# A transformer step on eight Trainium2 cores: the second feed-forward product taken in fp32 instead of in scaled fp16 halves

## The chip, the cores and the metric

One program runs on all 8 cores of one Trainium2 chip. Each core computes its own 264 of the 2112 tokens from the input to the output, with no exchange between cores. The metric is the device time of the slowest core in microseconds (us). Five engines run their own instruction lists and meet at semaphores: TensorE (PE, with its weight loads as PEld), VectorE (DVE), ScalarE (ACT), GpSimd (POOL) and SyncE (SP), whose list here is only waits and the start of transfers.

## What is computed

The change touches the feed-forward part of the reference, after attention:

```python
D_MODEL = 1024; D_FF = 2816          # 22 blocks of 128, 11 pairs of blocks
hp = hp + swiglu(rms_norm(hp, norm_ffn_g[l]), w_gate[l], w_up[l], w_down[l])

def swiglu(h, w_gate, w_up, w_down):
    g = jnp.einsum('bsd,df->bsf', h, w_gate)
    u = jnp.einsum('bsd,df->bsf', h, w_up)
    return jnp.einsum('bsf,fd->bsd', jax.nn.silu(g) * u, w_down)
```

Everything is fp32 in and out. The first product is the two lines with `w_gate` and `w_up`, the second is the one with `w_down`.

## The kernel before, in words

`phase_output_ffn` is the last of three phases. It computes the output projection, the norm of the residual, and then the feed-forward part, in 11 **pairs** of 128 hidden rows each. `H` (residualT) holds the residual as 8 blocks (d) of 128 x 264.

An fp32 matrix product is made of three fp16 products: each operand is scaled and split into a high and a low fp16 part, and high x high, high x low and low x high are added in PSUM. For a pair i:

- SP loads the gate and up weights (`F[n]`, 2 MB) and then the down weights (`DW[n]`, 1 MB) into buffers n = i % 3 (HOLD = 3). SP's list goes pair by pair: gate, up, down of pair i, then gate, up, down of pair i + 1 (`load_pair`, L2184 to L2199). From pair 3 on, gate and up wait until the low parts of pair i - 3 are made, and down waits for `d_lo`, the low part of the down weights of pair i - 3.
- DVE takes the largest magnitude of the weights in three reductions of 2048 elements a partition (`pair_max`, parts 0 and 1 over gate and up, part 2 over down; L2321). `pair_scales` makes powers of two from them: the exponents (L2330, L2334) are turned on PE (`turn_max`, L157), reduced (L160), put on a diagonal (`max_diagonal`, L163), spread over all partitions by PE (`spread_max`, L166), and then some 18 tiny instructions make the fields, the scales and `gain_scaled` (L2346 to L2383).
- ACT makes the high parts (L2524). For k below `DVE_K[i]` (5 of 8) DVE makes the low part straight from fp32 (`split_lo`, L2392); for the others ACT first scales in place (L2514) and POOL subtracts (L2219).
- ACT scales the down weights (L2530) and makes their high part (L2540), and POOL their low part (`down_lo`, L2225).
- PE makes `gate_up` of the pair in two halves f, 96 fp16 products of 128 x 264 (L2662 to L2664). ACT takes silu (L2546), DVE multiplies (`act_mul`, L2400), ACT and POOL split the activation (L2552, L2229).
- PE makes `down`: for each of 8 blocks d, 6 fp16 products into one of 4 PSUM banks (L2681 to L2683), and DVE adds the block to the residual (`add`, L2406).

The order is written out by hand, in a loop i that is staggered between engines. In step i, PE makes gate_up of pair i and then down of pair i - 1, with `turn_max(i + 2)` after block d = 0 of down and `spread_max(i + 2)` after d = 3. DVE begins step i with part 0 of `pair_max` of pair i + 2, then makes the low parts of pair i + 1, `act_mul(i, 0)`, the other reductions of pair i + 2, the exponents, `act_mul(i, 1)`, and then the 8 adds of pair i - 1 with the rest of `pair_scales(i + 2)` between them. `y_ok` counts the finished blocks of down over all pairs, `h_ok` the adds. All engines run their lists strictly in order, so a wait holds up all that stands behind it.

## Time and profile before

| | |
|---|---|
| time, median of 3 runs | 809.21 us (806.88 to 830.24) |
| profiled execution, its own time | 811.6 us |
| its span (slowest core, core 6) | 809.8 us |
| spans of the 8 cores | 789.6 to 809.8 us |
| busy: PE, DVE, ACT, POOL | 636.5, 555.5, 410.4, 221.0 us |
| mean granted TensorE clock, die 0 and die 1 | 0.919 and 0.905 |
| loop over pairs, from the first gate_up product to the end | 568.8 to 809.8 us |

Times are microseconds of one core's trace from its first instruction. A busy share over the span mixes three phases that have different limits, so the stretch from 500 us on is what has to be read here. In a line of a timeline the first number is the start, the second the duration, then engine, source line, operation, what is written and what is read, and in square brackets the idle time of the engine just before and what ended it. The granted clock is a share of TensorE's full speed of 2.4 GHz: 1.00 is 2.4 GHz and 0.50 is 1.2 GHz.

### The profile page before, as it was taken

Reading aid. Unit: us, or ns where it says so; the run is one execution under the profiler, and the core shown is the slowest. Engines: PE = TensorE matmul, PEld = TensorE weight load, DVE = VectorE, ACT = ScalarE, POOL = GpSimd, SP = SyncE. Lnnn points to the kernel's source line nnn. Section 1 sums busy time; section 2 is a strip of 40 time slices with the busy share of each in tenths; the row PEclk is TensorE's granted clock in tenths of the full one; section 3 lists DMA queues with packets and bytes.
Section 4 is the critical chain, followed back from the end, with each engine's and each line's share of the span. In section 5 each row is a group of like instructions: output and inputs, shape, how many; then the busy total and the mean of one; then the engine's idle time right before and its main releaser. Section 6 shows DMA issues by size and latency. Waiting matters only on the chain. (4 is left out here: it accounts for less than half of the span.)

```text
span 809.8 us, 12712 instructions; the slowest of 8 cores (789.6 to 809.8 us)
## 1 busy us (share of the span) xinstructions
PE 636.5 (79%) x4946; PEld 427.7 (53%) x4946; DVE 555.5 (69%) x1107; ACT 410.4 (51%) x641; POOL 221.0 (27%) x240
## 2 busy tenths in 40 slices
PE   1397798986988999996877785494858788888895
PEld 1143444543544444443656675374547666666785
DVE  2996953565664433235488984978799999999634
ACT  3344834556565443422246785625865555555511
POOL 1011051111111112111032345606344444444430
PEclk9999899998998888886579999588889999999997
DMA  8842001102412312004101000925444444440001
GB/s 260 259 131 70 29 10 46 56 7 57 99 30 74 89 37 72 11 14 104 63 1 54 1 2 2 278 88 150 162 156 156 157 156 156 157 157 1 2 1 54
DMA packets 45941, 69.02 MB, mean 85 GB/s; under 512 B 4020, under 2 KB 33172, under 8 KB 45882
## 3 DMA queue, kind: packets, MB, share of 16 engines
...
q8 instruction: 39, 0.64, 0.3%
...
## 5 line engine op out<-in xcount | busy, mean ns | idle before, releaser
L1265 PE MATMUL z_ps<-w_in_hi_lo,normT_hi 128*128 128x512 f16 (+1 forms) x352 | 141.9, 403 | 11.8 <-issue 4.5
L1266 PE MATMUL z_ps<-w_in_hi_lo,normT_hi 128*128 128x512 f16 (+1 forms) x352 | 141.3, 401 | 0.0
L1267 PE MATMUL z_ps<-w_in_hi_lo,normT_lo 128*128 128x512 f16 (+1 forms) x352 | 140.9, 400 | 0.0
L2662 PE MATMUL gate_up_ps<-ffn_inT_hi,w_in_hi_lo 128*128 128x264 f16 x352 | 98.5, 280 | 3.2 <-DVE ffn_inT_lo L2307 1.8
L2663 PE MATMUL gate_up_ps<-ffn_inT_lo,w_in_hi_lo 128*128 128x264 f16 x352 | 98.6, 280 | 0.0
L2664 PE MATMUL gate_up_ps<-ffn_inT_hi,w_in_hi_lo 128*128 128x264 f16 x352 | 98.5, 280 | 0.0
L1265 PEld LDWEIGHTS z_ps<-w_in_hi_lo,normT_hi 128*128 128x128 f16 x352 | 36.7, 104 | 55.6 <-issue 29.4
L2219 POOL TENSOR_TENSOR w_in_hi_lo<-gate_up,w_in_hi_lo 128x512 f16<-128x512 f32 x31 | 35.1, 1158 | 102.4 <-ACT w_in_hi_lo L2524 102.4
L1267 PEld LDWEIGHTS z_ps<-w_in_hi_lo,normT_lo 128*128 128x128 f16 x352 | 36.9, 105 | 45.3 <-issue 23.1
L591 DVE SCALAR_TENSOR_TENSOR norm_hi_lo<-x_tile,row_stats,norm_hi_lo 128x1024 f16<-128x1024 f32 x18 | 23.1, 1283 | 50.7 <-ACT norm_hi_lo L968 50.7
L1266 PEld LDWEIGHTS z_ps<-w_in_hi_lo,normT_hi 128*128 128x128 f16 x352 | 36.8, 105 | 38.4 <-issue 19.3
L535 POOL TENSOR_TENSOR z_keys_values<-z_keys_values,rotated_part 128x512 f32<-128x512 f32 x17 | 23.7, 1393 | 117.0 <-DVE rotated_part L630 117.0
L2681 PE MATMUL y_ps<-act_hi,w_in_hi_lo 128*128 128x264 f16 x176 | 49.4, 281 | 0.0
L2683 PE MATMUL y_ps<-act_hi,w_in_hi_lo 128*128 128x264 f16 x176 | 49.3, 280 | 0.0
L2682 PE MATMUL y_ps<-act_lo,w_in_hi_lo 128*128 128x264 f16 x176 | 49.3, 280 | 0.0
L2406 DVE SCALAR_TENSOR_TENSOR residualT<-y_ps,pair_scales,residualT 128x264 f32<-128x264 f32 x88 | 42.0, 486 | 10.0 <-PE y_ps L2683 10.0
L2524 ACT ACTIVATE w_in_hi_lo<-gate_up,gain_scaled 128x512 f16<-128x512 f32 x33 | 21.0, 710 | 53.2 <-DVE gain_scaled L2383 53.2
L1902 ACT ACTIVATE dp_hi_full<-ds_ps,scales 128x512 f16<-128x512 f32 x48 | 33.0, 688 | 25.2 <-PE do_ps L2013 23.8
L1656 POOL TENSOR_TENSOR dp_lo_full<-dp_full,dp_hi_full 128x512 f16<-128x512 f32 x24 | 29.9, 1252 | 55.0 <-ACT dp_full L1902 55.0
L2662 PEld LDWEIGHTS gate_up_ps<-ffn_inT_hi,w_in_hi_lo 128*128 128x128 f16 x352 | 34.7, 99 | 12.0 <-issue 4.8
L1212 PE MATMUL turn_ps<-identity,norm_hi_lo 128*128 128x128 f16 x288 | 23.2, 237 | 22.5 <-ACT norm_hi_lo L968 17.4
L1944 PE MATMUL dmax_ps<-keys_values,dqT_hi_hi 128*128 128x512 f16 (+3 forms) x88 | 27.4, 374 | 16.3 <-DVE drow_max_parts L1707 5.2
...
## 6 DMA issues: line engine op xcount, KB each, us to landing
...
gate_up<-in_w_gate SPq DMA_DIRECT2D x8, 1024.0 KB, 7.2
gate_up<-in_w_up SPq DMA_DIRECT2D x8, 1024.0 KB, 10.4
down<-in_w_down SPq DMA_DIRECT2D x8, 1024.0 KB, 8.4
keys_values<-in_w_in SPq DMA_DIRECT2D x6, 1024.0 KB, 12.4
w_in_hi_lo<-in_w_out SPq DMA_DIRECT2D x4, 1024.0 KB, 8.8
w_out_hi_lo<-in_w_gate SPq DMA_DIRECT2D x3, 1024.0 KB, 6.7
w_out_hi_lo<-in_w_up SPq DMA_DIRECT2D x3, 1024.0 KB, 9.4
```

Of the source, the lines that this page charges most:

```text
L1265: nc.tensor.matmul(out, xh, wh, start=kc == 0, stop=False)
L1266: nc.tensor.matmul(out, xh, wl, start=False, stop=False)
L1267: last = nc.tensor.matmul(out, xl, wh, start=False, stop=kc == KC - 1)
L1902: last = nc.scalar.activation(dst[u.buf][rows, 0:u.cols], SP[u.k % NS][rows, 0:u.cols], ACT.Exp, scale=SC[rows, S_SCD:S_SCD + 1])
L2219: nc.gpsimd.tensor_tensor(FL[i % 2][:, k, :].rearrange("p (w n) -> p w n", w=2), F[i % HOLD][:, k, :, :], FH[i % 2][:, k, :].rearrange("p ...
L2406: nc.vector.scalar_tensor_tensor(H[:, d, :], YP[y % YB][:, 0:NTOK], ps(i, F_YI), H[:, d, :], ALU.mult, ALU.add).then_inc(h_ok, 1)
L2662: nc.tensor.matmul(out, FH[x][:, k, c], nh, start=k == 0, stop=False)
L2663: nc.tensor.matmul(out, FH[x][:, k, c], nl, start=False, stop=False)
L2664: last = nc.tensor.matmul(out, FL[x][:, k, c], nh, start=False, stop=k == KC - 1)
L2681: nc.tensor.matmul(out, DH[n][:, f, dc(d)], AH[x][:, f, :], start=f == 0, stop=False)
L2682: nc.tensor.matmul(out, DH[n][:, f, dc(d)], AL[x][:, f, :], start=False, stop=False)
L2683: last = nc.tensor.matmul(out, DL[n][:, f, dc(d)], AH[x][:, f, :], start=False, stop=f == 1)
```

## The change

The second product is taken in fp32 on TensorE, straight from the loaded down weights and the fp32 activation: 2 instructions a block in the source in place of 6. What fed the fp16 form goes: part 2 of `pair_max`, the down and activation fields of the scales, `down_scaled`, `down_hi`, `down_lo`, `act_hi`, `act_lo`. `AF` becomes double-buffered with both halves in a buffer. DVE makes four low parts a pair instead of five, POOL four instead of three. The low part whose count `d_lo` released a down buffer is gone, so the load into `DW[n]` waits for `y_ok`, that is, until PE has finished all 8 blocks of down of pair i - 3.

```diff
@@ -2084,12 +2084,12 @@
 
 
 PAIRS = FF // (2 * P)
-(F_G, F_ACT, F_D, F_CU, F_GI, F_YI) = range(6)
-LEVELS = 16
+F_G, F_GI = range(2)
+LEVELS = 14
 LOCAL, TURNED = 2, 4
 YB = 4
 
-DVE_K = [0, 3] + [5] * (PAIRS - 2)
+DVE_K = [0, 3] + [4] * (PAIRS - 2)
 DVE_BEFORE = [sum(DVE_K[:i]) for i in range(PAIRS + 1)]
 POOL_BEFORE = [KC * i - n for i, n in enumerate(DVE_BEFORE)]
...
 
-        for n in range(HOLD):
-            for m, B in enumerate((DH, DL)):
-                B.append(WHL[:, (4 * n + 2 * m) * D:(4 * n + 2 * m + 2) * D].rearrange("p (f n) -> p f n", f=2))
-        AH, AL = ([g.sb(f"act_{h}{n}", [P, 2, NTOK], f16, ctx) for n in range(2)] for h in ("hi", "lo"))
-        SI, AF = ([g.sb(f"{m}{n}", [P, NTOK], f32, ctx) for n in range(2)] for m in ("silu", "act"))
-        PS = g.sb("pair_scales", [P, PAIRS, 6], f32, ctx)
+        SI = [g.sb(f"silu{n}", [P, NTOK], f32, ctx) for n in range(2)]
+        AF = [g.sb(f"act{n}", [P, 2, NTOK], f32, ctx) for n in range(2)]
+        PS = g.sb("pair_scales", [P, PAIRS, 2], f32, ctx)
         GS = [g.sb(f"gain_scaled{n}", [P, KC], f32, ctx) for n in range(2)]
-        ML = g.sb("pair_max", [P, 2, 3], f32, ctx)
-        FE = g.sb("pair_fields", [P, 9], f32, ctx)
-        FI = g.sb("pair_fields_int", [P, 6], i32, ctx)
+        ML = g.sb("pair_max", [P, 2, 2], f32, ctx)
+        FE = g.sb("pair_fields", [P, 5], f32, ctx)
+        FI = g.sb("pair_fields_int", [P, 2], i32, ctx)
         GP = [[g.ps(f"gate_up_ps{f}{w}", [P, 512], f32, ctx) for w in range(2)] for f in range(2)]
         YP = [g.ps(f"y_ps{n}", [P, 512], f32, ctx) for n in range(YB)]
...
-        third_across = Across(g, 3, turned(YP[0]), spread(YP[1]))
+        turned, spread = (lambda v: v[:, 0:P // 2].bitcast(f16)), (lambda v: v[:, P:P + 2])
+        first_across = Across(g, 2, turned(GP[1][1]), spread(GP[1][1]))
+        later_across = Across(g, 2, turned(GP[0][0]), spread(GP[0][1]))
+        third_across = Across(g, 2, turned(YP[0]), spread(YP[1]))
         across = lambda i: first_across if i < 2 else third_across if i == 2 else later_across
...
@@ -2195,7 +2192,7 @@
                     for w in range(2):
                         sp.dma_start(F[n][:, :, w, :], src[w][:, :, i * 2 * P:(i + 1) * 2 * P]).then_inc(gu_in[n], 16)
                     if i >= HOLD:
-                        sp.wait_ge(d_lo, i - HOLD + 1)
+                        sp.wait_ge(y_ok, KC * (i - HOLD + 1))
                     sp.dma_start(DW[n], down_rows[:, i, :, :]).then_inc(d_in[n], 16)
...
@@ -2241,14 +2229,9 @@
                 for k in range(DVE_K[0], KC):
                     split_lo(0, k)
                 rstd(0)
-                down_lo(0)
-                for i in range(PAIRS):
-                    for k in range(DVE_K[i + 1], KC) if i + 1 < PAIRS else ():
-                        split_lo(i + 1, k)
-                    act_lo(i, 0)
-                    if i + 1 < PAIRS:
-                        down_lo(i + 1)
-                    act_lo(i, 1)
+                for i in range(1, PAIRS):
+                    for k in range(DVE_K[i], KC):
+                        split_lo(i, k)
                 rstd(1)
 
...
@@ -2313,11 +2296,7 @@
                         return
                     if part == 0:
                         dve.wait_ge(gu_in[n], 32 * (i // HOLD + 1))
-                    if part == 2:
-                        dve.wait_ge(d_in[n], 16 * (i // HOLD + 1))
-                        v = DW[n].rearrange("p f n -> p (f n)")
-                    else:
-                        v = F[n][:, part * KC // 2:(part + 1) * KC // 2, :, :].rearrange("p k w n -> p (k w n)")
+                    v = F[n][:, part * KC // 2:(part + 1) * KC // 2, :, :].rearrange("p k w n -> p (k w n)")
                     nc.vector.tensor_reduce(ML[:, i % 2, part:part + 1], v, AX.X, ALU.max, apply_absolute_value=True).then_inc(ml_step, 1)
...
@@ -2326,12 +2305,12 @@
                         return
                     v = nc.vector
                     if n == 0:
-                        dve.wait_ge(ml_step, 3 * (i + 1))
-                        v.tensor_scalar(FI[:, 0:3], ML[:, i % 2, :].bitcast(i32), 23, None, ALU.arith_shift_right).then_inc(ex_step, 1)
+                        dve.wait_ge(ml_step, 2 * (i + 1))
+                        v.tensor_scalar(FI[:, 0:2], ML[:, i % 2, :].bitcast(i32), 23, None, ALU.arith_shift_right).then_inc(ex_step, 1)
                         return
                     if n == 1:
                         dve.wait_ge(ex_step, 2 * i + 1)
-                        v.tensor_copy(g.EXPS[:, 0:3], FI[:, 0:3]).then_inc(w_max, 1)
+                        v.tensor_copy(g.EXPS[:, 0:2], FI[:, 0:2]).then_inc(w_max, 1)
...
@@ -2351,31 +2330,21 @@
                     else:
                         dve.wait_ge(step, (LEVELS - 6) * i + n - 2)
                     if n == 2:
-                        v.tensor_tensor(fe(8), fe(5), fe(6), ALU.max)
-                        last = v.tensor_scalar(fe(7), fe(7), 30.0, 220.0, ALU.max, ALU.min)
+                        last = v.tensor_tensor(fe(4), fe(2), fe(3), ALU.max)
                     elif n == 3:
-                        last = v.tensor_scalar(fe(8), fe(8), 30.0, 220.0, ALU.max, ALU.min)
+                        last = v.tensor_scalar(fe(4), fe(4), 30.0, 220.0, ALU.max, ALU.min)
                     elif n == 4:
-                        last = v.tensor_tensor(fe(8), fe(8), col(S_EG), ALU.add)
+                        last = v.tensor_scalar(fe(4), fe(4), col(S_EG), None, ALU.add)
                     elif n == 5:
-                        v.tensor_scalar(fe(F_G), fe(8), -1.0, 393.0, ALU.mult, ALU.add)
-                        v.tensor_scalar(fe(F_ACT), fe(8), -2.0, 626.0, ALU.mult, ALU.add)
-                        last = v.tensor_scalar(fe(F_D), fe(7), -1.0, 266.0, ALU.mult, ALU.add)
+                        last = v.tensor_scalar(fe(F_G), fe(4), -1.0, 393.0, ALU.mult, ALU.add)
                     elif n == 6:
-                        last = v.tensor_scalar(FE[:, 0:3], FE[:, 0:3], 1.0, 254.0, ALU.max, ALU.min)
+                        last = v.tensor_scalar(fe(F_G), fe(F_G), 1.0, 254.0, ALU.max, ALU.min)
                     elif n == 7:
-
-                        v.tensor_scalar(fe(F_GI), fe(F_G), 245.0, -246.0, ALU.min, ALU.add)
-                        last = v.scalar_tensor_tensor(fe(F_YI), fe(F_D), -381.0, fe(F_ACT), ALU.add, ALU.add)
+                        v.tensor_copy(FI[:, F_G:F_G + 1], fe(F_G))
+                        last = v.tensor_scalar(fe(F_GI), fe(F_G), 245.0, -246.0, ALU.min, ALU.add)
                     elif n == 8:
-                        v.scalar_tensor_tensor(fe(F_CU), fe(F_ACT), -127.0, fe(F_GI), ALU.add, ALU.subtract)
-                        last = v.tensor_scalar(fe(F_YI), fe(F_YI), -254.0, -1.0, ALU.max, ALU.min)
+                        last = v.tensor_scalar(FI[:, F_GI:F_GI + 1], fe(F_GI), -1.0, None, ALU.mult)
                     elif n == 9:
-                        last = v.tensor_scalar(fe(F_CU), fe(F_CU), 1.0, 254.0, ALU.max, ALU.min)
-                    elif n == 10:
-                        v.tensor_copy(FI[:, 0:4], FE[:, 0:4])
-                        last = v.tensor_scalar(FI[:, 4:6], FE[:, 4:6], -1.0, None, ALU.mult)
-                    elif n == 11:
                         last = v.tensor_scalar(PS[:, i, :].bitcast(i32), FI[:, :], 23, None, ALU.arith_shift_left)
                     else:
                         if i > 1:
@@ -2394,16 +2363,16 @@
                                                    ALU.mult, ALU.subtract).then_inc(gu_lo, 1)
 
                 def act_mul(i, f):
-                    if i:
-                        dve.wait_ge(al_ok[f], i)
+                    if i > 1 and f == 0:
+                        dve.wait_ge(y_ok, KC * (i - 1))
                     dve.wait_ge(si_ok[f], i + 1)
-                    nc.vector.scalar_tensor_tensor(AF[f][:, :], GP[f][1][:, 0:NTOK], ps(i, F_CU), SI[f][:, :], ALU.mult, ALU.mult)\
+                    nc.vector.scalar_tensor_tensor(AF[i % 2][:, f, :], GP[f][1][:, 0:NTOK], ps(i, F_GI), SI[f][:, :], ALU.mult, ALU.mult)\
                         .then_inc(mul_ok[f], 1)
 
                 def add(i, d):
                     y = KC * i + d
                     dve.wait_ge(y_ok, y + 1)
-                    nc.vector.scalar_tensor_tensor(H[:, d, :], YP[y % YB][:, 0:NTOK], ps(i, F_YI), H[:, d, :],
+                    nc.vector.scalar_tensor_tensor(H[:, d, :], YP[y % YB][:, 0:NTOK], 1.0, H[:, d, :],
...
-                    if d < 2:
-                        pair_max(0, d + 1)
+                    if d == 0:
+                        pair_max(0, 1)
...
-                    if d in (4, 5, 6):
+                    if d in (4, 5):
                         pair_max(1, d - 4)
...
                     pair_max(i + 2, 1)
-                    pair_max(i + 2, 2)
                     for n in range(LOCAL):
                         pair_scales(i + 2, n)
                     act_mul(i, 1)
...
@@ -2580,13 +2525,7 @@
                     silu(i, 0)
                     for k in range(DVE_K[i + 1], KC) if more else ():
                         split_hi(i + 1, k)
-                    act_hi(i, 0)
-                    if more:
-                        down_scaled(i + 1)
                     silu(i, 1)
-                    if more:
-                        down_hi(i + 1)
-                    act_hi(i, 1)
...
@@ -2669,18 +2608,16 @@
                     if y == 0:
                         pe.wait_ge(w_read, 3)
                     if d == 0:
-                        pe.wait_ge(d_lo, i + 1)
+                        pe.wait_ge(d_in[n], 16 * (i // HOLD + 1))
                         for f in range(2):
-                            pe.wait_ge(al_ok[f], i + 1)
+                            pe.wait_ge(mul_ok[f], i + 1)
                         if i == 0:
                             pe.wait_ge(ho_ok, KC)
                     if y >= YB:
                         pe.wait_ge(h_ok, y - YB + 1)
                     out = YP[y % YB][:, 0:NTOK]
                     for f in range(2):
-                        nc.tensor.matmul(out, DH[n][:, f, dc(d)], AH[x][:, f, :], start=f == 0, stop=False)
-                        nc.tensor.matmul(out, DH[n][:, f, dc(d)], AL[x][:, f, :], start=False, stop=False)
-                        last = nc.tensor.matmul(out, DL[n][:, f, dc(d)], AH[x][:, f, :], start=False, stop=f == 1)
+                        last = nc.tensor.matmul(out, DW[n][:, f, dc(d)], AF[x][:, f, :], start=f == 0, stop=f == 1)
                     last.then_inc(y_ok, 1)
```

**SP's list**, the transfers of pairs 3, 4 and 5. The order tool names a semaphore by its first use in the program: before, `p1_dq_hi` is the count of low parts of down weights and `p1_z,p1_v_lo` the counts of low parts of gate and up weights. Before:

```order
L2199 DMA down<-in_w_down 128x2x1024 [waits p1_dq_hi]
L2196 DMA gate_up<-in_w_gate 128x8x256 [waits p1_z,p1_v_lo]
L2196 DMA gate_up<-in_w_up 128x8x256
L2199 DMA down<-in_w_down 128x2x1024 [waits p1_dq_hi]
L2196 DMA w_out_hi_lo<-in_w_gate 128x8x256 [waits p1_z,p1_v_lo]
L2196 DMA w_out_hi_lo<-in_w_up 128x8x256
```

In the changed kernel, where `p1_v_lo` is the count of finished blocks of down (`y_ok`):

```order
L2196 DMA down<-in_w_down 128x2x1024 [waits p1_v_lo]
L2193 DMA gate_up<-in_w_gate 128x8x256 [waits p1_z,p1_v_hi]
L2193 DMA gate_up<-in_w_up 128x8x256
L2196 DMA down<-in_w_down 128x2x1024 [waits p1_v_lo]
L2193 DMA w_out_hi_lo<-in_w_gate 128x8x256 [waits p1_z,p1_v_hi]
L2193 DMA w_out_hi_lo<-in_w_up 128x8x256
```

The order of the transfers is the same; the semaphore that down waits for is another, and the gate and up weights of the next pair stand behind that wait.

**DVE's list**, from the start of a step i of the loop. Before:

```order
L2321 TENSOR_REDUCE pair_max<-gate_up 128x1 [waits p1_window_init]
L2392 SCALAR_TENSOR_TENSOR w_in_hi_lo<-gate_up,gain_scaled,w_in_hi_lo 128x512 [waits p1_v_hi] x4
L2400 SCALAR_TENSOR_TENSOR act<-gate_up_ps,pair_scales,silu 128x264 [waits p1_wqT,p1_wkT_max_out]
L2321 TENSOR_REDUCE pair_max<-gate_up 128x1
L2321 TENSOR_REDUCE pair_max<-down 128x1 [waits p1_rs]
L2330 TENSOR_SCALAR pair_fields_int<-pair_max 128x3 [waits p1_const]
L2334 CAST max_exponents<-pair_fields_int 128x3 [waits p1_x_in0]
```

In the changed kernel:

```order
L2300 TENSOR_REDUCE pair_max<-gate_up 128x1 [waits p1_window_init]
L2361 SCALAR_TENSOR_TENSOR w_in_hi_lo<-gate_up,gain_scaled,w_in_hi_lo 128x512 [waits p1_k_hi,p1_k_lo]
L2361 SCALAR_TENSOR_TENSOR w_in_hi_lo<-gate_up,gain_scaled,w_in_hi_lo 128x512 [waits p1_k_lo] x3
L2369 SCALAR_TENSOR_TENSOR act<-gate_up_ps,pair_scales,silu 128x264 [waits p1_kT_out,p1_v_lo]
L2300 TENSOR_REDUCE pair_max<-gate_up 128x1
L2309 TENSOR_SCALAR pair_fields_int<-pair_max 128x2 [waits p1_const]
L2313 CAST max_exponents<-pair_fields_int 128x2 [waits p1_x_in0]
```

The step still begins with the reduction over newly loaded weights (`p1_window_init` is their arrival), one reduction and one low part fewer stand behind it.

**PE's list**, the second half of a step, in the changed kernel:

```order
L2603 MATMUL gate_up_ps<-ffn_inT_hi,w_in_hi_lo 128x264
L2620 MATMUL y_ps<-act,down 128x264 [waits p1_wqT,p1_wq_hi,p1_qT_out,p1_rs]
L2620 MATMUL y_ps<-act,down 128x264
L157 MATMUL gate_up_ps<-identity,max_exponents 128x128 [waits p1_qT_out,p1_rot_mul]
L2620 MATMUL y_ps<-act,down 128x264 [waits p1_wq_hi]
L2620 MATMUL y_ps<-act,down 128x264
```

The turn of the exponents (L157) keeps its place behind the first block of down, and seven blocks of down stand behind it.

## Rows read from the trace of the kernel before

**Rows 1.** The page: span, and busy time of each engine.
```profile
span 809.8 us, 12712 instructions; the slowest of 8 cores (789.6 to 809.8 us)
PE 636.5 (79%) x4946; PEld 427.7 (53%) x4946; DVE 555.5 (69%) x1107; ACT 410.4 (51%) x641; POOL 221.0 (27%) x240
```

**Rows 2.** Busy time by stretch, with its columns; the loop, then its end.
```profile
core 6: us, PE busy (x) PEld busy (x) DVE busy (x) ACT busy (x) POOL busy (x), PEclk, DMA share, GB/s
680.00:700.00 20.00, 16.18 (x144) 13.61 (x142) 19.23 (x40) 11.18 (x18) 8.74 (x6) 1.00 0.48 158
760.00:780.00 20.00, 20.00 (x180) 17.41 (x178) 8.42 (x16) 11.57 (x18) 8.75 (x6) 1.00 0.01 2
```

**Rows 3.** Timeline of DVE, one step of the loop.
```profile
657.12 2.28 DVE L2321 TENSOR_REDUCE pair_max<-gate_up 128x1 f32<-128x2048 f32 x1
659.31 3.39 DVE L2392 SCALAR_TENSOR_TENSOR w_in_hi_lo<-w_out_hi_lo,gain_scaled,w_in_hi_lo 128x512 f16<-128x512 f32 x5
...
663.13 2.27 DVE L2321 TENSOR_REDUCE pair_max<-gate_up 128x1 f32<-128x2048 f32 x1
665.32 2.27 DVE L2321 TENSOR_REDUCE pair_max<-down 128x1 f32<-128x2048 f32 x1
...
669.73 2.98 DVE L163 TENSOR_SCALAR max_diagonal<-identity,max_exponent_rows 128x3 f16<-128x3 f16 x1
...
677.56 2.28 DVE L2321 TENSOR_REDUCE pair_max<-gate_up 128x1 f32<-128x2048 f32 x1
```

**Rows 4.** Timeline of SP's queue, one pair, then DVE's first use of it.
```profile
666.70 0.37 SPq L2196 DMA_DIRECT2D w_out_hi_lo<-in_w_gate  x1
672.71 0.37 SPq L2199 DMA_DIRECT2D w_out_hi_lo<-in_w_down  x1
...
698.00 2.28 DVE L2321 TENSOR_REDUCE pair_max<-w_out_hi_lo 128x1 f32<-128x2048 f32 x1
```

**Rows 5.** DMA issues, 655 to 700 us: KB each, median us from issue to landing.
```profile
w_out_hi_lo<-in_w_down SPq DMA_DIRECT2D x1, 1024.0 KB, 7.5
```

**Rows 6.** The transfers of pair 2, issued together: first issue, landing of the last.
```profile
553.62 0.37 SPq L2196 DMA_DIRECT2D w_out_hi_lo<-in_w_gate  x1
...
554.66 2.50 SPq L2199 DMA_DIRECT2D w_out_hi_lo<-in_w_down  x1
...
w_out_hi_lo<-in_w_down SPq DMA_DIRECT2D x1, 1024.0 KB, 14.2
```

**Rows 7.** Timeline of PE, the turn of the exponents in a step.
```profile
668.06 0.23 PE L157 MATMUL gate_up_ps<-identity,max_exponents 128*128 128x128 f16 x1 [1.36 <-DVE max_exponents L2334]
```

**Rows 8.** Busy time by stretch: PE idle, and after it.
```profile
600.60:606.50 5.90, 0.00 (x1) 0.01 (x1) 5.81 (x7) 5.90 (x9) 4.03 (x4) 0.72 0.00 0
606.50:610.00 3.50, 3.50 (x17) 2.48 (x18) 2.56 (x5) 0.80 (x2) 2.94 (x1) 0.50 0.64 186
```

**Rows 9.** fp32 products: PE and PEld timelines, and the stretch at 802 us.
```profile
791.72 0.63 PE L2633 MATMUL gate_up_ps<-ones,squares 128*128 128x1 f32 x6
...
801.83 0.93 PEld L2641 LDWEIGHTS gate_up_ps<-rstd_diagonal,ones 128*128 128x128 f32 x4 [2.04 <-DVE rstd_diagonal L2295]
802.99 0.50 PEld L2641 LDWEIGHTS gate_up_ps<-rstd_diagonal,ones 8*128 8x128 f32 x2 [0.22 <-issue]
...
802.00:803.00 1.00, 1.00 (x5) 0.78 (x5) 0.00 (x0) 0.00 (x0) 0.00 (x0) 0.50 0.00 0
```

**Rows 10.** Timelines of DVE and POOL before the loop, and of DVE at the end.
```profile
560.96 4.41 DVE L2295 TENSOR_SCALAR rstd_diagonal<-identity,token_stats 128x128 f32<-128x128 f16 x3
561.25 4.10 POOL L2225 TENSOR_TENSOR w_in_hi_lo<-down,w_in_hi_lo 128x2048 f16<-128x2048 f32 x1 [1.36 <-ACT w_in_hi_lo L2540]
...
801.17 0.61 DVE L2295 TENSOR_SCALAR rstd_diagonal<-identity,token_stats 128x128 f32<-128x128 f16 x3 [0.96 <-POOL token_stats L2233]
```

**Rows 11.** Timeline of DVE: the last add of pair 0, and of pair 7.
```profile
614.98 0.48 DVE L2406 SCALAR_TENSOR_TENSOR residualT<-y_ps,pair_scales,residualT 128x264 f32<-128x264 f32 x1
...
758.34 0.48 DVE L2406 SCALAR_TENSOR_TENSOR residualT<-y_ps,pair_scales,residualT 128x264 f32<-128x264 f32 x1
```

42 lines of the change are left out of this document (6 added, 36 removed).

## The prediction, made before the changed kernel ran

> **What bounds the kernel now.** The page comes first [rows 1]: no engine is busy all the time, so the limit must be read by stretch. The change acts in the loop over 11 pairs. In its steady part the stretches show DVE busy 19.2 of 20 us and PE 16.2 of 20, at the full clock of 2.4 GHz [rows 2]: DVE bounds the steady steps. At the end, where no more weights are reduced, PE is busy 20.0 of 20 us. There 180 fp16 products start in 20 us, 0.111 us each, and PE is the bound.
>
> DVE's timeline gives the step: 677.56 - 657.12 = 20.4 us [rows 3]. Its first instruction is the reduction over the gate and up weights of pair i + 2. These have long landed: the transfer that starts at 666.70 is first read at 698.00, 31.3 us later [rows 4], and the pair has landed at 672.71 + 7.5 = 680.2 us [rows 4, 5]. So prefetch has 18 us to spare now.
>
> **What the change takes away.** A step of DVE loses one reduction (2.3 us), one low part (3.39 / 5 = 0.68) and about seven tiny instructions (about 1 us). The diagonal costs 2.98 us [rows 3] though it writes three columns: before the loop the same kind of wait shows, 4.41 us for three diagonals that take 0.61 us at the end, and it ends with POOL's low part of the down weights, 561.25 + 4.10 = 565.35 [rows 10]. That POOL work goes, so I take 0.25 us for the diagonal. DVE would come down to about 20.4 - 2.3 - 0.7 - 1.0 - 2.7 = 13.7 us of work a step. ACT loses four copies a pair and gains little; its chain to silu stays about as long as DVE's part ahead of `act_mul`.
>
> **What it adds on PE.** Down is 48 fp16 products a pair, 5.3 us. It becomes 16 fp32 products. A row of the profile shows each fp32 product as two instructions: 6 rows for the 3 of a square sum, 0.63 us [rows 9], so 0.10 us each with one column. With 128 columns at half clock, four take 802.99 - 801.83 = 1.16 us, 0.29 each, thus 0.145 us at full clock [rows 9]. Extending these two points to 264 columns gives 0.19; scaling the second by columns gives 0.30. The first counts a weight load that does not grow with columns, so I stay near it: 0.22 us an instruction, 0.44 a product, 0.88 a block, 7.0 us a pair. Ends kept: 0.19 and 0.30. PE then has 96 x 0.111 + 7.0 = 17.7 us a step.
> The Trainium skill says (FP8 and Floating Point Precision, TensorE Precision Notes) that true FP32 takes four passes through the array. As an estimate from that and the 0.111 us row, a product is 0.44 us, which sides with my value and not with the scaled row; by the scaled row the sum below would be 23 us higher. No run here shows a 264-column fp32 product yet.
>
> **What it moves: the load of the next pair.** The down buffer is now released by `y_ok`. The wait stands in SP's list ahead of gate and up of the following pair. Call T the moment when PE ends down of pair i - 1, at the end of step i. Only then may SP issue down of pair i + 2, and behind it gate and up of pair i + 3. But step i + 1 of DVE starts right there, and its first instruction reads gate and up of pair i + 3. The 31 us of prefetch become nothing. It happens for pairs 4 to 10, steps 2 to 8: seven times.
>
> How long is the load? In the loop the three transfers of a pair need 680.2 - 666.7 = 13.5 us from first issue to last landing [rows 4, 5]. With all three issued together, while other transfers followed, it was 554.66 + 14.2 - 553.62 = 15.2 us [rows 6]. I take 13.5, and keep 12.5 and 15.2.
>
> **The new step, from T = 0.** DVE idles until 13.5. Then reduction (2.2, start to start), four low parts and `act_mul` (663.13 - 659.31 = 3.8, less one low part: 3.1), second reduction 2.2 [rows 3]. From the start of the last reduction to the turn on PE the trace shows 668.06 - 665.32 = 2.7 us [rows 3, 7], which replaces that 2.2. Sum: 13.5 + 2.2 + 3.1 + 2.7 = 21.5 us until PE's turn of the exponents can run. PE has meanwhile made gate_up (to 10.7) and block 0 of down (to 11.6), and then stands at the turn with seven blocks behind it: 9.9 us idle. In the trace an idle stretch of 5.9 us brought the granted clock down, and it stayed at 0.50 for the next 3.5 us of full work [rows 8]. So after the turn (0.3) come 3.5 us at 1.2 GHz, in which two blocks pass (1.76 each), then five at 0.88 (4.4) and the end of the last product (0.3): 30.0 us. ACT's and POOL's splits lie inside DVE's idle time. The DVE adds keep up with PE.
> Against 20.5 us now, (758.34 - 614.98) / 7 [rows 11], seven steps cost 7 x 9.5 = 66.5 us more. Without the half clock a step would be 28.2.
>
> **Before and after these steps.** Before the loop the diagonals no longer wait for POOL, 4.41 - 0.61 = 3.8 us [rows 10]; two reductions and some tiny instructions (5.5 us) go ahead of them too, but there DVE waits for PE's output projection, so I count 1.7 of those: 5.5 us gained. Steps 0 and 1 have their weights early. They lose three reductions, tiny instructions and two waits for POOL, and pay 1.8 for fp32 and again half clock at the turn: about 5 us gained. So T of step 1 comes 10 us earlier. Behind step 8, PE is the bound. Three downs at 7.0 in place of 5.3 us: +5.
>
> **Sum.** +66.5 - 10 + 5 = +61.5, say 62 us. The profiled execution took 811.6 us, 2.4 us above the median of 809.2; the change should take its like to 873 and the median to **871 us**.
>
> **Rivals.**
> (1) *The loads are early enough.* If the wait for `y_ok` passed 14 us before DVE asks, as rows 4 might suggest with their 18 us to spare, PE would be the bound: 17.7 plus turn and spread, 18.1 us a step. Then 7 x (18.1 - 20.5) = -17, -10 and +5 give -22: **787 us**, faster. For it speaks how far prefetch runs now; against it, that the order of waits leaves no such freedom: DVE's step begins behind the add of the very block that releases SP. It decides from a landing at most 1 us after T.
> (2) *fp32 products do not overlap their weight loads.* Then an instruction costs the column time of two fp16 passes, 0.22, and its load besides. Four loads take 0.93 us at half clock, 0.23 each [rows 9], thus 0.12 at full clock if they follow the clock and 0.23 if not: 1.36 to 1.8 us a block. On the path lie 7 blocks in 7 steps and 24 at the end, 73 blocks, at 0.48 to 0.92 more: +35 to +67, **906 to 938 us**. The 0.145 us for 128 columns speaks against it.
> (3) *Stall as forecast, but the clock holds*, since PE idles only from 11.6 to 21.5: 7 x 1.8 = 13 us less, **858 us**. Rows 8 speak against it.
> (4) *A balance*: the burst lands in half the time, because all 16 queues are free when it starts. With 6 to 7 us the step is 23 us and the sum 1 to 2% above now. Rows 5 and 6 allow no such thing, with the queues full from start to end.
>
> **Numbers.** Forecast, the mechanism with its bounds: 0.82; rival (3) 0.05; (2) 0.04; (1) 0.05; (4) 0.04. A measurement of this kernel tells about 2% from no change. Faster by over 2%: 0.05 (rival 1). Within 2%: 0.04 (rival 4). Slower: 0.91. The range: load time 12.5 or 15.2 moves the sum by -7 or +12, fp32 at 0.19 or 0.30 an instruction by -9 or +23, the clock by -13 or, if low for twice as long, +12. Not all fall to one side; 848 to 902 us takes in two of the three low ends together or two of the high ones, and rival (3).
>
> **What the trace will show.** Right, if steps of DVE are about 30 us; if each of steps 2 to 8 has some 13 us of idle DVE ahead of the first reduction, ended by a DMA; if in SP's queue down, gate and up are issued together right behind the last block of down; if PE idles about 10 us ahead of L157, ended by DVE, with the clock at 0.50 around it; if blocks of down start 0.88 us apart at full clock; and if the diagonal takes about 0.25 us. It is wrong if gate and up are issued well before the last block of down ends, if DVE's step is near 18 us with PE full, or if a block takes over 1.2 us at full clock.

## The result: slower by 6%, and the profile after

The changed kernel took 862.21 us (median of 4 runs, 860.29 to 874.15), the kernel before 812.36 us beside it (4 runs, 806.88 to 830.24): ratio 1.063, 95% interval 1.057 to 1.069. The range of 848 to 902 us holds it, and the median is 9 us under the forecast of 871. In some executions of every kernel here one or more pairs of cores have a lower granted clock and take longer; the ratios and the times called best below are of the executions least touched by that.

The page of the profiled execution (862.52 us, slowest core 0), its lines that answer [rows 1], the chain, and the two groups that matter. In the groups the columns are busy us, mean ns of one, then idle us just before with what ended most of it:

```profile
span 860.7 us, 12173 instructions; the slowest of 8 cores (846.1 to 860.7 us)
PE 669.0 (78%) x4770; PEld 456.0 (53%) x4770; DVE 489.3 (57%) x1010; ACT 368.4 (43%) x606; POOL 171.8 (20%) x216
...
PE 12%; DMA 10%; DVE 8%; issue 7%; ACT 3%; POOL 2%; SPq 1%; POOLq 0%; DVEq 0%
...
L2620 PE MATMUL y_ps<-act,down 128*128 128x264 f32 x256 | 75.2, 455 | 0.0
L2300 DVE TENSOR_REDUCE pair_max<-gate_up 128x1 f32<-128x2048 f32 x16 | 36.5, 2278 | 60.1 <-DMA gate_up<-in_w_up 60.1
```

VectorE lost 66 us of work, and the kernel is 50 us slower. The last line says where to look: DVE's reduction over gate and up, the first instruction of its step, stood 60.1 us for the DMA of the up weights. Another group, where those weights lie in the third buffer, adds 23.8 us, so it is 83.9 us in seven waits; here are the waits of the loop and the end (us in total, times, longest us):

```profile
DVE pair_max L2300 <- DMA gate_up<-in_w_up: 60.1, 5, 14.1
PE gate_up_ps L157 <- DVE max_exponents L2313: 55.9, 8, 10.1
```

SP's queue in one step (where [rows 4] had 6 us between gate and down, and 25 us from the last of them to the first use):

```profile
681.97 0.37 SPq L2196 DMA_DIRECT2D down<-in_w_down  x1
682.44 0.42 SPq L2193 DMA_DIRECT2D gate_up<-in_w_gate  x1
682.90 0.58 SPq L2193 DMA_DIRECT2D gate_up<-in_w_up  x1
```

Down of one pair and gate and up of the next leave within a microsecond, at the moment the last block of a down product ends. The eight such moments run from 589.81 to 800.17 us: (800.17 - 589.81) / 7 = 30.05 us a step, where [rows 11] gave 20.5. DVE and PE in steps of this loop:

```profile
604.92 2.29 DVE L2300 TENSOR_REDUCE pair_max<-gate_up 128x1 f32<-128x2048 f32 x1 [14.15 <-DMA gate_up<-in_w_up]
665.75 2.29 DVE L2300 TENSOR_REDUCE pair_max<-gate_up 128x1 f32<-128x2048 f32 x1 [11.45 <-DMA gate_up<-in_w_up]
695.01 2.29 DVE L2300 TENSOR_REDUCE pair_max<-gate_up 128x1 f32<-128x2048 f32 x1 [12.07 <-DMA gate_up<-in_w_up]
...
676.60 0.23 DVE L163 TENSOR_SCALAR max_diagonal<-identity,max_exponent_rows 128x2 f16<-128x2 f16 x1
...
673.75 0.29 PE L157 MATMUL gate_up_ps<-identity,max_exponents 128*128 128x128 f16 x1 [6.79 <-DVE max_exponents L2313]
673.83 4.44 PE L2620 MATMUL y_ps<-act,down 128*128 128x264 f32 x12
```

From the issue at 681.97 to the reduction at 695.01 it is 13.0 us; the three steps shown have 15.1, 12.4 and 13.0, all seven 12.2 to 15.1. In the step with 12.4 us the turn of the exponents (L157) follows 20.4 us behind T (653.34), and the step ends 681.97 - 673.75 = 8.2 us later. This step has the shortest end of the seven: on average the turn comes 20.95 us behind T and the step ends 9.1 us after the turn (8.2 to 9.6).

Stretches of this trace, columns as in [rows 2]: end of gate_up and idle, the turn, the blocks behind it, and the end of the kernel:

```profile
690.00:700.00 10.00, 5.72 (x39) 4.27 (x36) 4.99 (x6) 1.21 (x3) 3.75 (x4) 0.84 0.33 103
700.00:706.00 6.00, 2.99 (x8) 2.38 (x9) 4.37 (x9) 0.00 (x0) 0.00 (x0) 0.57 0.00 0
706.00:712.00 6.00, 6.00 (x27) 4.79 (x26) 3.19 (x15) 0.00 (x0) 0.00 (x0) 0.86 0.00 0
806.00:820.00 14.00, 14.00 (x76) 11.43 (x74) 3.97 (x9) 3.11 (x7) 4.50 (x4) 0.81 0.00 0
```

Two things lower the clock here. Around the turn, PE has idled and the clock reads 0.57 in the mean, between its levels of 1.2 and 2.4 GHz, as forecast from [rows 8]. In finer stretches it reads 0.50 from the turn on, for 3.2 to 6.0 us, 5.0 on average over the seven steps, and then 1.00. But it also reads 0.81 while PE works without a pause, which the kernel before did not show in its last stretch (1.00, [rows 2]).

**Why +50 and not +62.** The two medians are not of like executions. In those of the kernel before, one or two cores come out of the attention part late, and the slowest core is the time: spans were 790 to 794 us on cores 0 to 5 and 807 to 810 on cores 6 and 7. Its trace says why: from 280 to 360 us, in the projections ahead of attention, cores 6 and 7 had a clock of 0.81 with PE busy 80 of 80 us, the other six 0.97. The last of those products (L1267) started at 352.7 us on core 0 and at 366.1 on core 6, 13.4 of the 16.5 us by which core 6 was late at its first residual add. Core 0 against core 0 it is 793.2 to 860.7, +67.5. On a second chip the changed kernel's best execution took 858.92 us, and those of the kernel before 796.5 to 797.1: +62.

### The profile page after: what moved, and what is told of

Its sections match the earlier page's. It is cut to its first block and busy times, and to the rows that moved or that the text cites. A ratio compares the mean times of both kernels' runs of the same rounds, so it can differ in the third digit from the quotient of the medians.

```text
span 860.7 us, 12173 instructions; the slowest of 8 cores (846.1 to 860.7 us)
## 1 busy us (share of the span) xinstructions
PE 669.0 (78%) x4770; PEld 456.0 (53%) x4770; DVE 489.3 (57%) x1010; ACT 368.4 (43%) x606; POOL 171.8 (20%) x216
## 5 line engine op out<-in xcount | busy, mean ns | idle before, releaser
L1265 PE MATMUL z_ps<-w_in_hi_lo,normT_hi 128*128 128x512 f16 (+1 forms) x352 | 135.8, 386 | 13.7 <-DVE w_in_hi_lo L831 4.9
L1266 PE MATMUL z_ps<-w_in_hi_lo,normT_hi 128*128 128x512 f16 (+1 forms) x352 | 135.1, 384 | 0.0
L1267 PE MATMUL z_ps<-w_in_hi_lo,normT_lo 128*128 128x512 f16 (+1 forms) x352 | 134.8, 383 | 0.0
L2601 PE MATMUL gate_up_ps<-ffn_inT_hi,w_in_hi_lo 128*128 128x264 f16 x352 | 105.0, 298 | 2.7 <-DVE ffn_inT_lo L2290 2.2
L2603 PE MATMUL gate_up_ps<-ffn_inT_hi,w_in_hi_lo 128*128 128x264 f16 x352 | 105.4, 299 | 0.0
L2602 PE MATMUL gate_up_ps<-ffn_inT_lo,w_in_hi_lo 128*128 128x264 f16 x352 | 105.3, 299 | 0.0
L2216 POOL TENSOR_TENSOR w_in_hi_lo<-gate_up,w_in_hi_lo 128x512 f16<-128x512 f32 x37 | 41.7, 1157 | 180.6 <-ACT w_in_hi_lo L2492 180.6
L2620 PE MATMUL y_ps<-act,down 128*128 128x264 f32 x256 | 75.2, 455 | 0.0
L2300 DVE TENSOR_REDUCE pair_max<-gate_up 128x1 f32<-128x2048 f32 x16 | 36.5, 2278 | 60.1 <-DMA gate_up<-in_w_up 60.1
L2375 DVE SCALAR_TENSOR_TENSOR residualT<-y_ps,residualT 128x264 f32<-128x264 f32 x88 | 38.0, 431 | 48.7 <-PE y_ps L2620 47.5
L2620 PEld LDWEIGHTS y_ps<-act,down 128*128 128x128 f32 x256 | 56.1, 228 | 11.9 <-issue 0.6
L1267 PEld LDWEIGHTS z_ps<-w_in_hi_lo,normT_lo 128*128 128x128 f16 x352 | 35.7, 101 | 41.4 <-issue 4.9
L157 PE MATMUL gate_up_ps<-identity,max_exponents 128*128 128x128 f16 x10 | 2.8, 275 | 55.9 <-DVE max_exponents L2313 55.9
L2601 PEld LDWEIGHTS gate_up_ps<-ffn_inT_hi,w_in_hi_lo 128*128 128x128 f16 x352 | 36.9, 105 | 13.5 <-issue 4.9
L2602 PEld LDWEIGHTS gate_up_ps<-ffn_inT_lo,w_in_hi_lo 128*128 128x128 f16 x352 | 36.9, 105 | 8.7 <-issue 0.2
L2603 PEld LDWEIGHTS gate_up_ps<-ffn_inT_hi,w_in_hi_lo 128*128 128x128 f16 x352 | 37.1, 105 | 8.1
## 6 DMA issues: line engine op xcount, KB each, us to landing
keys_values<-in_w_in SPq DMA_DIRECT2D x6, 1024.0 KB, 12.3
w_out_hi_lo<-in_w_up SPq DMA_DIRECT2D x3, 1024.0 KB, 11.5
```

The lines of the kernel that those rows point to most:

```text
L1265: nc.tensor.matmul(out, xh, wh, start=kc == 0, stop=False)
L1266: nc.tensor.matmul(out, xh, wl, start=False, stop=False)
L1267: last = nc.tensor.matmul(out, xl, wh, start=False, stop=kc == KC - 1)
L2216: nc.gpsimd.tensor_tensor(FL[i % 2][:, k, :].rearrange("p (w n) -> p w n", w=2), F[i % HOLD][:, k, :, :], FH[i % 2][:, k, :].rearrange("p ...
L2300: nc.vector.tensor_reduce(ML[:, i % 2, part:part + 1], v, AX.X, ALU.max, apply_absolute_value=True).then_inc(ml_step, 1)
L2375: nc.vector.scalar_tensor_tensor(H[:, d, :], YP[y % YB][:, 0:NTOK], 1.0, H[:, d, :], ALU.mult, ALU.add).then_inc(h_ok, 1)
```

## Experiments

Three rival theories went in. **A**: SP's wait for `y_ok` holds the next gate and up. **B**: the fp32 products make PE the bound. **C**: the transfers are late whatever they wait for. Where theories are lettered otherwise, the text says so.

**1. Gate and up ahead of the held down load.** Edit of SP's program (`load_pair` is split into `load_gate_up` and `load_down`, not shown):

```diff
-                for i in range(PAIRS):
-                    load_pair(i)
+                for i in range(HOLD):
+                    load_gate_up(i)
+                    load_down(i)
+                for i in range(HOLD, HOLD + 2):
+                    load_gate_up(i)
+                for i in range(HOLD, PAIRS):
+                    if i + 2 < PAIRS:
+                        load_gate_up(i + 2)
+                    load_down(i)
```

> The changed kernel, with SP's list in another order: gate and up of pair i + 2 stand ahead of down of pair i, so they no longer stand behind its wait for y_ok. Theory A (the new wait holds up the load behind it): the idle DVE time ahead of the first reduction goes, PE becomes the bound. At the full clock a step is 17.7 us of products and some 0.5 for the exponents, and the time is 862 - 7 x (30.05 - 18.2) = 779 us; if the dense stretches run at the 0.81 that the changed kernel's trace shows in gate_up, a step is up to 22 us and the time about 806. Theory B (the step is long because of the fp32 products or the turn of the exponents, wherever the load stands): 855 to 865 us.

Measured: 803.27 us at best, median 819.92, against a best of 796.5 to 797.5 for the kernel before. DVE no longer waits for any DMA. The step is 21.93 us on each core looked at, 8.1 under the changed kernel's. Yet it is not the 18.1 of rival (1). All eight cores had a mean clock of 0.885 to 0.892. Core 0, a stretch of the loop:

```profile
640.00:660.00 20.00, 20.00 (x118) 15.96 (x117) 13.83 (x30) 6.61 (x12) 4.52 (x4) 0.81 0.47 158
```

PE is busy all the time at 0.81 of full speed, and 17.7 / 0.81 = 21.9. That is the branch of A that named 806 us. A holds for the stall; what the clock does was open.

**2. The same wait, but gate and up first behind it.**

```diff
+                for i in range(HOLD, PAIRS):
+                    sp.wait_ge(y_ok, KC * (i - HOLD + 1))
+                    if i + 1 < PAIRS:
+                        load_gate_up(i + 1)
+                    load_down(i)
```

> The changed kernel; the wait for y_ok stays where it is and still holds up both transfers, but behind it gate and up of the next pair are issued first and down second. Theory A: DVE waits for 2 MB instead of 3 MB; the landing of up comes about 3 us earlier (12.6 us after the first issue in the changed kernel, some 9.7 here), 7 x 2.9 = 20 us less: 842 us. If the wait counts and the length of the transfer does not: 862.

Measured: ratio 1.077 (1.074 to 1.080), 860.07 us. The steps averaged 26.7 us on core 0 and 27.7 on core 5, which set the time; 27.2 had been forecast. But core 5 had come late out of attention (clock 0.80 from 280 to 360 us in the projections, 0.97 on core 0), so the 842 us did not come. It ran again on another chip:

> The kernel with the same wait, but gate and up issued ahead of the down weights behind it, once more, since its profile was of a disturbed execution. Expected from the first look: the up weights land 10 us after the issue and not 12, DVE waits 9 to 10 us and not 11 to 12, the step is 27 to 28 us and not 29.7 to 30, so 14 to 20 us under the changed kernel: 840 to 845. If it is 858 again, the load's landing is not what sets the step.

Measured: 838.62 us (834.69 to 844.24), ratio 1.053 (1.050 to 1.057). DVE's wait in two steps of core 6:

```profile
682.98 2.29 DVE L2310 TENSOR_REDUCE pair_max<-gate_up 128x1 f32<-128x2048 f32 x1 [8.92 <-DMA gate_up<-in_w_up]
710.93 2.29 DVE L2310 TENSOR_REDUCE pair_max<-w_out_hi_lo 128x1 f32<-128x2048 f32 x1 [9.08 <-DMA w_out_hi_lo<-in_w_up]
```

The up weights landed 10.1 to 10.4 us after their issue (medians by buffer), in place of 11.9 to 12.3 in experiment 5. Six steps on core 6 average (759.37 - 588.96) / 6 = 28.4 us, on core 0 27.4. Only the place of 1 MB in the burst was changed, and 20 us of the 62 went: the landing of the burst sets the step.

**3. The turn of the exponents behind block 3 of down, the spread behind block 5.**

```diff
-                            if d == 0 and i > 0:
+                            if d == 3 and i > 0:
                                 turn_max(i + 2)
-                            if d == 3 and i > 0:
+                            if d == 5 and i > 0:
```

> The changed kernel with PE's turn of the exponents behind block 3 of down instead of block 0, and the spread behind block 5. By the chain of the prediction PE then has four blocks behind the turn instead of seven. The turn still comes at T + 21.5; two blocks pass at half clock, two at full clock: a step of 27.4 us instead of 30.05, 844 us. If the shorter idle time keeps the clock up, some 1.7 us a step more, 832 us. If what stands behind the turn is not on the path: 862.

Measured: 841.03 us at best (844 forecast), median 856.42. The steps of core 0 were 27.1 to 27.4 us (27.4 forecast). PE's idle time is then partly filled with blocks that stood behind the turn, 6.1 us at most ahead of it; DVE still waits for the DMA, up to 11.5 us. So the turn's place was worth nearly 3 us a step, and cures nothing.

**4. The kernel before, with only the wait.** All fp16, all work kept:

```diff
+                    if i > HOLD:
+                        sp.wait_ge(y_ok, KC * (i - HOLD))
                     for w in range(2):
                         sp.dma_start(F[n][:, :, w, :], src[w][:, :, i * 2 * P:(i + 1) * 2 * P]).then_inc(gu_in[n], 16)
```

> The kernel before, fp16 products and all, with one wait added: gate and up of pair i (from pair 4 on) wait for the last block of down of pair i - 4, the moment at which the changed kernel issues them. Theory A: the late load alone makes the loss. Load of 2 MB 10 us, reduction 2.2, five low parts and act_mul 3.8, reduction 2.2, last reduction to the turn 2.7, turn 0.3, 3.5 us at half clock, 4.4 blocks at 0.66 and 0.3: a step of 27.9 us against 20.4, +52 us, about 862. Theory B (fp32 makes the loss): 810 us, as before.

Measured: 889.74 us (889.33 to 890.87), ratio 1.116 (1.113 to 1.119). This is the cleanest evidence against B: with no fp32 product in down, the hold alone brings the loss. How large it is has to be read core by core. Against the best 796.5 us the median is 92 us more, but in each of the four executions one or two pairs of cores had a mean clock of 0.844 to 0.850 and set the time; in the trace it is cores 6 and 7, with 0.81 from 280 to 360 us. Core 0 took 865.0 us where core 0 of the kernel before took 793.2: 72 us for the hold, where 52 had been expected. Its steps average (782.57 - 596.22) / 6 = 31.1 us between issues of gate weights, and not 27.9; those of core 6 are 30.4 to 33.4. The trace gives a reason, here of core 6:

```profile
669.94 4.05 DVE L2336 CAST max_exponents<-pair_fields_int 128x3 f16<-128x3 int32 x1
...
669.91 4.06 POOL L2227 TENSOR_TENSOR w_in_hi_lo<-down,w_in_hi_lo 128x2048 f16<-128x2048 f32 x1 [3.37 <-ACT w_in_hi_lo L2542]
```

A copy of three columns begins 0.03 us behind POOL's low part of the down weights, and ends with it. On both cores this is the median length of that copy (4.05 us, in place of 0.17), while the diagonal behind it is back at 0.23. The late load has pushed the chain of ACT and POOL for down behind it, so that POOL's long operation now meets DVE on the path to the turn. I had left that chain where it was. A copy 3.9 us longer is about the 3.2 us that the step has too much; no run takes it away, so that share is argued.

**5. The changed kernel again, on another chip.**

> The changed kernel itself, once more, so that the other kernels of this chip have it beside them. All theories: 30.0 us from one load of down weights to the next in the feed-forward loop (30.05 in its first profile), DVE idle 11 to 12 us ahead of its first reduction of each step for the up weights, about 860 us in all. If the step were under 29 here, the 30 us would be a matter of the chip it ran on.

Measured: 858.92 us at best, median 876.48. Core 0's steps are (793.21 - 585.21) / 7 = 29.7 us. Here gate_up ran at the full clock (1.00 in the third line). Core 0, idle, turn and gate_up:

```profile
690.00:697.00 7.00, 0.00 (x0) 0.00 (x0) 6.93 (x9) 0.00 (x0) 0.00 (x0) 0.75 0.00 0
697.00:704.00 7.00, 6.78 (x25) 5.55 (x26) 3.68 (x13) 0.00 (x0) 0.00 (x0) 0.77 0.00 0
704.00:716.00 12.00, 12.00 (x104) 10.32 (x103) 2.02 (x12) 7.46 (x13) 3.65 (x4) 1.00 0.77 257
...
697.23 0.29 PE L157 MATMUL gate_up_ps<-identity,max_exponents 128*128 128x128 f16 x1 [8.71 <-DVE max_exponents L2313]
```

PE idles 8.7 us ahead of the turn in place of 6.8, and the step is the same: 0.81 in gate_up costs nothing while DVE waits for the load anyway.

**6. A fourth down buffer.** Order as in the changed kernel, the wait one pair further back:

```diff
+        DW.append(WHL[:, 0:4 * D].bitcast(f32).rearrange("p (f n) -> p f n", f=2))
...
-                    if i >= HOLD:
-                        sp.wait_ge(y_ok, KC * (i - HOLD + 1))
-                    sp.dma_start(DW[n], down_rows[:, i, :, :]).then_inc(d_in[n], 16)
+                    m = i % (HOLD + 1)
+                    if i > HOLD:
+                        sp.wait_ge(y_ok, KC * (i - HOLD))
+                    sp.dma_start(DW[m], down_rows[:, i, :, :]).then_inc(d_in[m], 16)
...
```

> The changed kernel with a fourth buffer for the down weights, so that the load of down weights waits for the last block of the pair four back, which is over a step earlier; order and everything else as in the changed kernel. Theory A (the wait for y stands in SP's list ahead of the next gate and up loads and holds them): the hold is gone in this way too, DVE idles under 1 us for a DMA, the step is 21.9 us as with the loads put in another order (801 to 804 us profiled), PE without a pause at a granted clock of 0.81. Theory B (it was the new order of that experiment, with gate and up two pairs early, that helped, not the wait): step 28 or more, 850 or more. Theory C (memory traffic: loads that land late whatever waits they have): the up weights land 11 or more us after their issue and DVE still waits for them.

Measured: 775.83 us at best, median 791.50. SP, DVE and a stretch of core 0 (the fourth buffer lies in `w_in_hi_lo`):

```profile
640.81 0.37 SPq L2198 DMA_DIRECT2D w_in_hi_lo<-in_w_down  x1
641.28 0.41 SPq L2194 DMA_DIRECT2D w_out_hi_lo<-in_w_gate  x1
641.74 0.58 SPq L2194 DMA_DIRECT2D w_out_hi_lo<-in_w_up  x1
...
641.69 2.28 DVE L2302 TENSOR_REDUCE pair_max<-gate_up 128x1 f32<-128x2048 f32 x1
...
640.00:660.00 20.00, 20.00 (x145) 16.79 (x144) 16.84 (x40) 7.94 (x14) 4.50 (x4) 1.00 0.49 158
```

The three transfers still leave together, and DVE still starts its reduction at that very moment, but over a pair that was issued a step earlier: no wait. The step is 18.2 us (659.04 - 640.81), PE full at the clock 1.00. B and C fall: all fp32 products are in, the bursts are as dense, and at best the kernel is 20 us faster than before, 775.83 against 796.5 us. Once more, for an interval, and beside it the kernel of experiment 1:

> The kernel with the fourth down buffer once more, for an interval against the kernel before. It took 775.8 us in its one undisturbed execution, where the kernel before took 796.5 to 797.1. Theory A (steps of 18.2 us against 20.4, all of PE's time used at a clock of 1.00, and 12 us less ahead of the loop): 776, ratio 0.974. Theory B (with PE without a pause the clock falls to 0.81 on other chips, as in the experiment with gate and up first): 17.7 / 0.81 = 21.9 us a step, about 802, ratio 1.007.

> The kernel with gate and up two pairs early once more, on the chip of the fourth buffer. PE does the same work in both. Theory A (the clock of 0.81 belonged to the chip and the execution, not to the order of the loads): steps of 18.2 us at 1.00 or 21.9 at 0.81, the same as the fourth buffer in the same state, 776 or 802 us. Theory B (the order costs something itself): longer than the fourth buffer by over 5 us at the same clock.

Measured: the fourth buffer has ratio 0.975 (0.973 to 0.977) to the kernel before, from its two executions at 776.04 and 777.02 us; **but 6 of its 8 executions had a pair of cores at 0.81, took 800 to 802 us, and the median of all is 801.04**, where 9 of 11 of the kernel before took 795.9 to 796.9. Gate and up first gave 802.71 us. One execution of the fourth buffer shows both clocks side by side (mean of a whole core: 0.886 where the loop ran at 0.81, 0.921 where it ran at 1.00):

```profile
core 0: 798.3 us, clock 0.886
core 1: 798.2 us, clock 0.886
core 2: 772.2 us, clock 0.921
core 3: 769.0 us, clock 0.923
```

In the run with gate and up first, core 0 had 21.9 us a step and 800.3 us, core 4 18.2 us and 768.9 us: the same two numbers. So the order of the loads costs nothing of its own, and 0.81 against 1.00 is worth 25 us to a kernel whose PE has no pause.

**7. POOL's low part of the down weights in eight pieces**, in the kernel before:

```diff
-                    nc.gpsimd.tensor_tensor(DL[n], DW[n], DH[n], ALU.subtract).then_inc(d_lo, 1)
+                    for f in range(2):
+                        for d in range(0, D, D // 4):
+                            e = slice(d, d + D // 4)
+                            last = nc.gpsimd.tensor_tensor(DL[n][:, f, e], DW[n][:, f, e], DH[n][:, f, e], ALU.subtract)
+                    last.then_inc(d_lo, 1)
```

> The kernel before, with POOL's low part of the down weights (128x2048, 4.06 us) in eight pieces of 256 columns. Theory A (before is bound by DVE, whose diagonal of 128x3 takes 2.98 us because POOL's long operation holds it): the diagonal falls to 0.8 us or less, the step from 20.4 to 18.2, seven or eight steps: -16 us. Theory B (PE's clock falls to 0.81 as soon as PE has hardly a pause, as in the experiments with fp32 products): 16.2 us of PE work take 20.0, so the step is 20.0 to 20.4 and the time -3 us to 0. Theory C (short pieces cost POOL more than they free DVE): the eight pieces take over 6 us and the step is longer than 20.4.

Measured: ratio 0.986 (0.979 to 0.993), 782.13 and 788.83 us at best, though the median of all four, 798.74, is no better than before. These two executions carry the ratio, and one of them still had cores 0 and 1 at 0.88. Diagonal and POOL of core 0, a step:

```profile
664.60 0.23 DVE L163 TENSOR_SCALAR max_diagonal<-identity,max_exponent_rows 128x3 f16<-128x3 f16 x1
...
663.49 5.08 POOL L2228 TENSOR_TENSOR w_in_hi_lo<-down,w_in_hi_lo 128x256 f16<-128x256 f32 x8 [1.37 <-ACT w_in_hi_lo L2544]
```

The diagonal now runs in 0.23 us in the middle of POOL's 5.08 us; where POOL's operation was whole, it took 2.98 [rows 3]. Core 0's steps are 18.4 to 18.9 us, two are 19.7, 19.0 on average against 20.4, and it took 777.6 us, 15.6 less than core 0 of the kernel before (16 forecast): A. So 1.4 of the 6.7 us that the change was to take off DVE's step was to be had in fp16 with five lines. What B said is seen as well, on other cores of the same execution. Core 2, where every product of the loop is fp16:

```profile
660.00:680.00 20.00, 20.00 (x151) 15.97 (x149) 18.90 (x41) 11.74 (x17) 10.01 (x15) 0.81 0.51 158
```

Cores 2 to 5 ran the loop like this, cores 0 and 1 mostly at 1.00. Core 2's steps average (707.69 - 590.17) / 6 = 19.6 us. The clock of 0.81 does not need fp32 products.

**8. The kernel before, with the fp16 product of the two low parts as a fourth.**

```diff
+                        nc.tensor.matmul(out, DL[n][:, f, dc(d)], AL[x][:, f, :], start=False, stop=False)
```

> The kernel before, with a fourth fp16 product in each half of a down block, low part by low part: 16 more instructions of 0.11 us a pair, so PE has 16.2 + 1.8 = 18.0 us of work a step, as much as with fp32 products (17.7), all of it fp16. Theory A (the granted clock of 0.81 comes with how much PE has to do): clock 0.81 in the loop, step 18.0 / 0.81 = 22.2, +12 us. Theory B (it comes with fp32 products): clock stays 1.00, DVE remains the bound, step 20.4, no change of the time (within 3 us).

Measured: ratio 1.019 (1.017 to 1.021), 811.18 and 812.47 us at best. Two stretches of core 0:

```profile
660.00:680.00 20.00, 17.29 (x155) 14.58 (x153) 19.18 (x40) 11.73 (x17) 8.48 (x6) 1.00 0.43 136
680.00:700.00 20.00, 19.62 (x161) 16.12 (x158) 17.38 (x40) 11.73 (x17) 5.95 (x6) 0.91 0.38 128
```

Neither theory alone. In this execution all eight cores had a mean clock of 0.913 to 0.917, and the loop was mostly at 1.00, so as much fp16 work as the fp32 kernel has need not bring 0.81; in four of its six executions one or two pairs had means of 0.85 to 0.89, without a trace. That it comes with fp32 products alone is excluded by 7. But the step was 21.14 us, 0.7 above the kernel before, and one was 22.8. DVE did not hide 1.8 us more of PE, as I had expected. From 620 to 740 us DVE of core 0 waited 6.8 us for blocks of down, about 1.2 a step, where core 0 of the kernel before waited 2.3, about 0.4; and the diagonal, still held by POOL, took 3.22 us in place of 2.98.

## Why the prediction held, step by step

- **The hold: right.** Down, gate and up are issued together at T, DVE waits 11 to 14 us, PE 6.4 to 10.1 us ahead of L157. Taking the hold away by two unlike edits (1 and 6) ends DVE's wait, and adding it alone to the fp16 kernel (4) brings the loss.
- **The load: 13.5 us forecast, 12.2 to 15.1 measured, 13.0 on average.** That it came so close is in part luck. The 13.5 us of [rows 4, 5] are 6.0 us in which SP had not yet issued the down weights, and 7.5 us for them to land; the only row with three transfers issued together was the 15.2 us of [rows 6]. With 12.4 us in one step the turn came there 20.4 us after T and not 21.5; the 8.0 us from the first reduction to the turn are as worked out.
- **The step: 30.0 us forecast, 30.05 measured**, 29.7 on the second chip. Two misses cancelled: the turn came after 20.95 us on average (21.5 forecast), and the rest took 9.1 us (8.5 forecast), since the clock stayed at 0.50 for 5.0 us on average and not for 3.5. The forecast had this from one event, [rows 8], and had named up to twice as long as a bound.
- **PE's idle time: 9.9 us forecast, 6.8 measured in the step shown, mis-sized.** I had gate_up at full clock; it ran at 0.81. With full clock it was 8.7 in the step shown of experiment 5, 8.4 to 10.4 over its seven steps. The step hangs on the DMA and DVE, so this missed nothing in the sum.
- **fp32: 0.22 us an instruction, right.** DVE's adds behind down blocks start at 680.20, 681.09 and 681.98 us, with the clock at 1.00; they are 0.89 apart, four instructions each. (The 455 ns in the group above are the length of one row, and rows overlap.) The Trainium skill (FP8 and Floating Point Precision, TensorE Precision Notes) states four passes for true FP32; an estimate from that and 0.111 us a pass is 0.44 us a product, and the measured 0.445 agrees. Scaling the 128-column row by columns (0.30) was wrong: 0.145 us at 128 columns and 0.2225 at 264 are not in proportion.
- **The diagonal: 0.25 us forecast, 0.23 measured.** That POOL's operation held it is shown by 7, where the kernel is otherwise the same; in the step of [rows 3] that operation ran from 668.62 to 672.68 us, and the diagonal ended at 672.71. Two more fit: DVE's copy in 4, and `rstd_diagonal`, 4.41 us in [rows 10] and 0.61 after. The Trainium skill (SBUF — State Buffer, Who interferes with whom) says that a DVE `cast` or `tensor_scalar` in its 2-port mode and a GpSimd instruction lock each other out for a whole instruction, while `tensor_reduce` never contends on this chip. The operations of 0.23 and 0.17 us that were held agree, and so do the reductions: the two of [rows 3] at 663.13 and 665.32 us took 2.27 us each while POOL worked on 128x512 from 663.21 to 666.62.
- **Ahead of the steady steps: -10 forecast, -10.4 measured.** T of step 1 went from 614.98 [rows 11] to 589.81 us, 25.2 earlier, but 14.8 of that lie ahead of the change (first residual add at 529.30 and 514.54 us), where the core shown of the kernel before was late and the core shown of the changed one was not.
- **The end: +5 forecast, +9.1 measured on the profiled core; the term that missed.** From T of step 8 to the end it was 809.8 - 758.34 = 51.5 us before and 860.7 - 800.17 = 60.5 after. On the second chip, with the end at clock 1.00, it was 850.7 - 793.21 = 57.5, +6.0. So the three fp32 downs cost what was said, and the other 3 us are the clock of 0.81, which the prediction did not have: in no row of the kernel before that I read was the clock 0.81.
- **The sum.** Terms as measured: 7 x 9.55 = +67, -10, +9 make +66 for one core; core 0 against core 0 it was +67.5, of which 1.8 lie ahead of the change (first residual add at 512.77 and 514.54 us). The forecast of +62 was 4 us under the +66 through the last term. Against the medians, +50, it was 12 us over: the core that sets the time of the kernel before was late ahead of the change, and I carried that delay over to the changed kernel, whose slowest core did not have it. This step, from the profiled execution to the median, is the other one that missed.
- **Rivals.** (1) named a price of 787 us for early loads. Made so by 6, it has steps of 18.2 us (18.1 worked out) and 20.7 us less than the kernel before beside it (22 worked out). That it reads 776 and not 787 is the base: 796.6 us on that chip, 809.2 in the runs shown. (2), fp32 loads not overlapped, is excluded by 0.89 us a block. (3), clock holds, by 0.50 behind the turn. (4), the burst in half the time, by 12.2 to 15.1 us.

What stays open is when the clock goes to 0.81. It is not the fp32 products: the trace of the kernel before has it in the projections on cores 6 and 7, in rows that I had not read, where the products are fp16, and the one of 7 has it in an fp16 loop. It was seen on pairs of cores and, in 1, on all eight, and PE without a pause was seen at both values with the same program (6): the executions at 776 and 777 us had no core with a mean under 0.917.
